# Fourteen modulation sums: ones as weights, the accumulator as the moving operand, and a column pick on VectorE

**Profiler page.** How to read it: one execution, slowest core, us unless ns; L and a number is a source line. 1 busy time by engine, 2 the same in 40 slices (tenths; PEclk the granted TensorE clock), 3 DMA queues, 4 the chain that set the end, 5 groups by cost and what they waited for, 6 DMA issues and landing times. The chain is left out here.

```text
span 2309.1 us, 24144 instructions
## 1 busy us (share of the span) xinstructions
PE 2169.5 (94%) x9884; PEld 1732.1 (75%) x9884; DVE 1020.2 (44%) x1449; ACT 700.1 (30%) x943; POOL 352.2 (15%) x279
## 2 busy tenths in 40 slices
PE   4999999999989999999999998998888999999998
PEld 4887788888767945577888887886555678888877
DVE  5656644544543245554232235334566342223243
ACT  2222322122233234423222232434333232222242
POOL 2203411001312000024000013001111111001120
PEclk8999799999989968899999997998788999999999
DMA  8654354654312200022323321321000322232230
GB/s 306 212 187 148 138 188 161 240 183 155 119 56 73 92 0 1 1 73 77 97 82 111 95 69 46 112 77 47 1 1 1 110 82 92 82 119 91 73 110 37
DMA packets 178718, 227.70 MB, mean 99 GB/s; under 512 B 5109, under 2 KB 162543, under 8 KB 178607
## 3 DMA queue, kind: packets, MB, share of 16 engines
q1 hardware_dynamic: 177008, 225.33, 29.5%
q10 hardware_dynamic: 1598, 0.82, 0.1%
HBM read 224.04 MB, written 2.10 MB: 98 GB/s over the span
## 5 line engine op out<-in xcount | busy, mean ns | idle before, releaser
L518 PE MATMUL bank<-operand_hi,w_hi 128*128 128x512 f32 x1704 | 674.3, 396 | 13.2 <-issue 7.8
L521 PE MATMUL bank<-operand_hi,w_lo 128*128 128x512 f32 x1704 | 671.9, 394 | 7.1 <-DVE w_lo L1461 7.1
L524 PE MATMUL bank<-operand_lo,w_hi 128*128 128x512 f32 x1704 | 671.9, 394 | 2.7 <-DVE operand_lo L1532 2.3
L1461 DVE TENSOR_TENSOR w_lo<-w_raw,w_hi 128x2048 fp32r<-128x2048 f32 (+2 forms) x170 | 368.7, 2170 | 616.3 <-ACT w_hi L1010 608.1
L518 PEld LDWEIGHTS bank<-operand_hi,w_hi 128*128 128x128 f32 x1704 | 325.3, 191 | 83.6 <-issue 14.4
L521 PEld LDWEIGHTS bank<-operand_hi,w_lo 128*128 128x128 f32 x1704 | 324.9, 191 | 77.6 <-DVE w_lo L1461 10.0
L1010 ACT ACTIVATE w_hi<-w_raw 128x2048 fp32r<-128x2048 f32 (+2 forms) x170 | 297.5, 1751 | 279.6 <-PE bank L524 166.7
L524 PEld LDWEIGHTS bank<-operand_lo,w_hi 128*128 128x128 f32 x1704 | 324.5, 190 | 75.4 <-DVE operand_lo L1532 5.5
L2129 POOL TENSOR_TENSOR hidden_lo<-scratch,hidden_hi 128x512 fp32r<-128x512 f32 x80 | 102.2, 1299 | 1017.7 <-DVE scratch L1619 809.0
L521 PE MATMUL bank<-hidden_hi,w_lo 128*128 128x512 f32 x624 | 243.2, 390 | 3.1 <-DVE w_lo L1461 3.1
L518 PE MATMUL bank<-hidden_hi,w_hi 128*128 128x512 f32 x624 | 244.8, 392 | 1.0 <-ACT w_hi L1010 1.0
(11 more groups left out here) (323 smaller groups left out, 2199.5 us busy)
## 6 DMA issues: line engine op xcount, KB each, us to landing
mod_raw<-in_w_ada_dram SPq DMA_DIRECT2D x42, 1024.0 KB, 5.5
w_raw<-in_ffn_w_gate_dram SPq DMA_DIRECT2D x22, 1024.0 KB, 5.4
w_raw<-in_ffn_w_up_dram SPq DMA_DIRECT2D x22, 1024.0 KB, 5.4
w_raw<-in_conv_w_in_dram SPq DMA_DIRECT2D x12, 1024.0 KB, 5.2
w_raw<-in_ffn_w_down_dram SPq DMA_DIRECT2D x16, 768.0 KB, 4.4
w_raw<-in_w_in_dram SPq DMA_DIRECT2D x12, 1024.0 KB, 5.3
w_raw<-in_w_gate_dram SPq DMA_DIRECT2D x11, 1024.0 KB, 5.3
w_raw<-in_w_up_dram SPq DMA_DIRECT2D x11, 1024.0 KB, 5.3
```

Source lines behind the costliest of these rows:

```text
L518: e.matmul(bank, wh[:, k, c], hi[k], start=first, stop=False)
L521: e.matmul(bank, wl[:, k, c], hi[k], start=False, stop=False)
L524: ins = e.matmul(bank, wh[:, k, c], lo[k], start=False, stop=stop and last)
L1461: e.tensor_tensor(w_lo[i % 2][:, 0:n], w_raw[i % 3][:, 0:n], w_hi[i % 2][:, 0:n].bitcast(F32), ALU.subtract).then_inc(*mark(lo_cut, "lo", i))
```

**Timings so far.**

- time, median of 3 (lowest, highest): 2314.71 us (2311.36, 2318.05)
- profiled execution: 2310.91 us
- its span: 2309.1 us
- TensorE matmul busy: 2169.5 us (94%)
- TensorE weight load busy: 1732.1 us (75%)
- VectorE busy: 1020.2 us (44%)
- ScalarE busy: 700.1 us (30%)
- GpSimd busy: 352.2 us (15%)
- TensorE busy, 100 to 200 us: 100.00 of 100 us, granted clock 1.00
- VectorE busy, 100 to 200 us: 63.82 of 100 us
- TensorE busy, 500 to 590 us: 90.00 of 90 us, granted clock 1.00
- VectorE busy, 500 to 590 us: 44.60 of 90 us

**Reference program.**

```
c_act = jax.nn.silu(c)                                   # (1, 1024)
for l in range(DEPTH):                                   # 2 layers
    sh1, sc1, g1, sh2, sc2, g2 = jnp.split(c_act @ w_ada[l] + b_ada[l], N_MOD, axis=-1)
    h = modulate(x, sh1, sc1)                            # x * (1 + scale) + shift
    ...
        kv_shift, kv_scale = jnp.split(silu(c) @ w_ada_kv + b_ada_kv, 2, axis=-1)
    ...
    x = layer_norm(DEEPNORM_ALPHA * x + g1 * y, ln1_g[l], ln1_b[l])
    h = modulate(x, sh2, sc2)
    y = swiglu(h, ...)
    x = layer_norm(DEEPNORM_ALPHA * x + g2 * y, ln2_g[l], ln2_b[l])
```

**Patch.** TensorE's eight matmuls with one moving column per segment (`m_acc` blocks as weights, a column of ones moving) become two with 512 moving columns (a 128x128 block of ones as weights, halves of `m_acc` moving), into banks 6 and 7. Every partition of a bank then holds all 512 sums. VectorE multiplies each bank, seen as four blocks of 128 columns, by the identity repeated four times, into `diag`, and reduces each block over its columns, which leaves on partition `p` the sum of column `p` of each block. The bias is added from there. From segment 5 on, the sum on TensorE waits until the first layer norm has centred its last tile.

```diff
-        mod_c = cols[:, 30 * DT:31 * DT]
+        mod_c, mod_cols = cols[:, 30 * DT:31 * DT], cols[:, 31 * DT:32 * DT]
...
             def mod_sum(seg):
-                for s in due(seen, ("mod_used", 4 * seg + 3), ("mods", seg - 1) if seg else ("vecs",), ("small",)):
-                    e.wait_ge(*s)
-                for j in range(DT):
-                    ins = e.matmul(B[7][:, j:j + 1], m_acc[seg % 2][:, j * P:(j + 1) * P], ones_col, start=True, stop=True)
+                for s in due(seen, ("mod_used", 4 * seg + 3), ("mods", seg - 1) if seg else ("vecs",), ("small",),
+                             ("centred", 0, DT - 1) if seg >= 5 else None):
+                    e.wait_ge(*s)
+                for half in range(2):
+                    ins = e.matmul(B[6 + half][:, :], ones, m_acc[seg % 2][:, half * S:(half + 1) * S], start=True, stop=True)
                 ins.then_inc(*mark(sums_full, "mod_sum", seg))
...
             def mod_add(seg):
                 name, layer, i = SEGS[seg]
                 c = COLUMN["b_ada"] + (layer * 6 + i) * DT if name == "w_ada" else COLUMN["b_ada_kv"] + i * DT
-                for s in due(seen, ("mod_sum", seg), ("vecs",)):
-                    e.wait_ge(*s)
-                e.tensor_tensor(mods[:, seg * DT:(seg + 1) * DT], B[7][:, 0:DT], vecs[:, c:c + DT], ALU.add).then_inc(
+                square_of = lambda ap: ap.rearrange("p (j q) -> p j q", j=TT)
+                for half in range(2):
+                    for s in due(seen, ("mod_sum", seg), ("mod_cols", seg, 0) if half else ("mods", seg - 1) if seg else ("vecs",)):
+                        e.wait_ge(*s)
+                    e.tensor_tensor(square_of(diag), square_of(B[6 + half][:, :]), ident.unsqueeze(1).to_broadcast((P, TT, P)), ALU.mult).then_inc(
+                        *mark(dve_mods, "mod_diag", seg, half))
+                    for s in due(seen, ("mod_diag", seg, half)):
+                        e.wait_ge(*s)
+                    e.tensor_reduce(mod_cols[:, half * TT:(half + 1) * TT], square_of(diag), mybir.AxisListType.X, ALU.add).then_inc(
+                        *mark(dve_mods, "mod_cols", seg, half))
+                for s in due(seen, ("mod_cols", seg, 1), ("vecs",)):
+                    e.wait_ge(*s)
+                e.tensor_tensor(mods[:, seg * DT:(seg + 1) * DT], mod_cols, vecs[:, c:c + DT], ALU.add).then_inc(
                     *mark(dve_mods, "mods", seg))
```

More of the change, by code:

```diff
@@ L108 @@
     matmul = transpose = activation = tensor_tensor = tensor_scalar = scalar_tensor_tensor = step
-    tensor_copy = memset = reciprocal = tensor_tensor_scan = tensor_tensor_reduce = step
+    tensor_copy = memset = reciprocal = tensor_tensor_scan = tensor_tensor_reduce = tensor_reduce = step
     dma_start = preload_act_table_set = wait_ge = then_inc = step
```

**After the run.** About level: a run takes 0.47% more time than it did.

The changed kernel took 2325.38 us (median, 2323.72 to 2327.3) against 2314.38 us for the one before: ratio 1.0047, 95% interval 1.003 to 1.0065. It is 11 us slower.

What follows compares the result with a forecast made beforehand. Up to 590 us the projections' matrix multiplications on TensorE were taken as the bound. Start 5.2, wait 7.3 and sums 0.5 gave +13 us on 2314.7: 2328 us predicted, between 2320 and 2335.

Steps and rivals of the forecast that it cites:

- The start: First two segments, before the first projection: VectorE's added sum work is exposed, 2 x 2.6 = +5.2 us.
- the reduction: VectorE's new column sums out of PSUM, two per segment: priced at 0.6 us each, like the 0.50 us row.
- The wait for bank 6: Segment 5, behind the first layer norm: the sum must wait for the last centring, +7.3 us net.
- The delay itself: First projection behind the first layer norm: starts at 260.0 instead of 250.89 us, 9.1 us late.
- the part that comes back: Behind segment 5's wait: operands and low weights ready, half-clock stretch partly passed, 1 to 2.5 us regained.
- TensorE's sums: All 14 segments: four 512-column passes for sixteen one-column passes, close to even, 0 to 1 us in all.
- The other eleven segments: Segments behind the start, forecast as twelve: VectorE's added 2.6 us each hides in its slack.
- the strongest rival: All segments: added VectorE work delays low cuts and banks; 7 to 9 us stay with eleven new-form segments; no chance given.
- The other side: Start and first layer norm: full clock some 10 us earlier, some 10 us back in each, near 2307 us; chance 0.03.

**Why the prediction was right.**

The forecast was 2328 us, slower by 13; it came out at 2325.38, slower by 11 (7 to 15 by the interval of the ratio), for the two reasons that were named. The main cause of the loss is where two new dependencies stand, not how much work was added: the first two segments' sums are picked by VectorE before the first projection can start, which put that start off by 5.7 us, and the sum behind the first layer norm waits for a PSUM bank, which cost 5.4 to 5.8 us. With the three segments concerned back in the old form, and eleven in the new one, the loss was gone (ratio 0.9998).

1. **The start: forecast 5.2 us, measured 5.7.** Before the first projection nothing covers VectorE: the column pick of segment 0 stands ahead of the last accumulations, that of segment 1 ahead of the operands. With segments 0 and 1 put back to the old form the first projection started at 41.97 us instead of 47.15, and the time fell by 5.4 us, from 2325.38 to 2319.97. Over all six profiles this start lay between 41.11 and 41.97 us in the old form and at 46.93 and 47.15 in the new one. The step that was a little small is the reduction, priced at 0.6 us by a tensor-scalar row of 0.50; it took 0.686, about the same as the product beside it (0.688), so that a segment's pick took 2.75 us, not 2.6. The Trainium skill ("VectorE: DVE Perf Modes", section "The perf-mode tier table (the rule you actually need)") lists a reduction and an f32 product of two tensors both at one element a cycle, and an f32 tensor-scalar operation within SBUF at up to twice that rate. The trace agrees: 0.686 and 0.688 against 0.504 us for 512 columns.

2. **The wait for bank 6: forecast 7.3 us, measured 5.4 to 5.8.** What ends the wait was foreseen: TensorE idled 8.76 us until the last centring of the layer norm. It was needed only because half of the sums moved into a bank that the layer norm still read. The size is read between two marks on TensorE, from the spread of the layer norm to the first matmul of the next layer norm's mean: 360.3 us with the whole change and 360.7 with the start put back, against 354.9 in both kernels in which segment 5 had the old form and no wait. (The original kernel took 355.6; the 0.6 less is what the cheaper sums save, see 3.) Added alone to the kernel before, this wait made it 7.2 us slower (ratio 1.0037, 1.0024 to 1.005), with no other work changed: there the projection started its second pass 9.1 us later behind the spread than before (14.8 against 5.7 us), and 1.9 us came back, as forecast. The delay itself was forecast right: 9.1 us, and in the changed kernel the second pass of the projection started 8.8 us late beyond the 5.55 us carried in from the start (265.85 against 251.47). What was sized too small, for the new form of the sum, is the part that comes back, forecast at 1 to 2.5 us and measured at 3.3. The rows before, then those of the same passes after:

```profile
251.47 0.63 PE L521 MATMUL bank<-operand_hi,w_lo 128*128 128x512 f32 x1
256.16 0.44 PE L518 MATMUL bank<-operand_hi,w_hi 128*128 128x512 f32 x1
264.37 0.39 PE L518 MATMUL bank<-operand_hi,w_hi 128*128 128x512 f32 x1
265.69 0.50 PE L521 MATMUL bank<-operand_hi,w_lo 128*128 128x512 f32 x1 [0.93 <-DVE w_lo L1461]
...
265.85 0.40 PE L522 MATMUL bank<-operand_hi,w_lo 128*128 128x512 f32 x1
268.35 0.39 PE L519 MATMUL bank<-operand_hi,w_hi 128*128 128x512 f32 x1
276.51 0.39 PE L519 MATMUL bank<-operand_hi,w_hi 128*128 128x512 f32 x1
276.74 0.39 PE L522 MATMUL bank<-operand_hi,w_lo 128*128 128x512 f32 x1
```

   The eleven distances between passes that followed at half clock before (251.47 to 256.16, 4.7 us) now took 2.5, and the 1.3 us between two passes at 264.37 and 265.69, in which TensorE had waited for low weights, became 0.2. Together 2.2 + 1.1 = 3.3 us. The two are coupled: in all three kernels without the wait TensorE resumed 19.94 us behind the spread, when VectorE had the low weights ready, although the pass ahead had started 18.6 us behind the spread in one of them and 19.0 in the other two, where the clock had returned later. There a clock that returns sooner would have brought nothing.

3. **TensorE's sums: forecast 0 to +1 us, measured slightly negative.** At full clock, from the last pass ahead of a sum to the third pass behind it, it took 2.41 us (140.03 to 142.44) against 2.49 before (134.34 to 136.83). The 354.9 us above against 355.6 before say the same: 0.6 us less over the eight segments summed in that stretch in the new form. So sixteen one-column passes cost about the same as four of 512 columns. The profile lists sixteen weight loads of 0.19 us beside the former and four beside the latter; that these loads are what the small passes cost is likely, but no run separates it.

4. **The other eleven segments: forecast hidden, and hidden.** With segments 0, 1 and 5 in the old form and eleven in the new one, 30.2 us of new work stayed on VectorE and the ratio was 0.9998 (0.9988 to 1.0008). This settles the strongest rival, that the extra VectorE time delays low weights and banks everywhere.

5. **The other side, that long moving operands bring back TensorE's clock and the time falls to 2307.** The time went the other way, but a small effect of this kind may exist at the layer norm. Behind an idle stretch of 8.76 us, TensorE was back at full clock 3.7 and 4.3 us behind the start of a sum of 512-column passes (265.85, 261.98), and 7.4 us behind the start of a sum of one-column passes (264.61). The wait with the one-column sum cost 7.2 us between the two marks of point 2, the wait with the 512-column sum 5.4 and 5.8: 1.5 to 1.9 us, once. At the start nothing of the kind shows: the full clock came 6.7 to 8.4 us behind the first projection in the four profiles with the old form there, and 6.8 and 7.5 us behind it in the two with the new form. That spread of 1.7 us among kernels that run the same instructions there is why three profiles at the layer norm do not settle it.

The terms fit the whole, within their intervals. 4.4 us are left when the start is put back (2.3 to 6.5), 6.9 when segment 5 is (4.2 to 9.7), and 11 with both in. The two errors of size, 0.5 us too little at the start and 1.5 to 1.9 too much for the wait, partly cancel, and part of the closeness of 13 to 11 is due to that.

The two profiled executions are further apart at their end, 12.7 us, than where the first feed-forward part is done, 10.3 us. That is not part of the cause: behind that point all kernels run the same instructions, and their profiles took between 1707.8 us (the one before) and 1713.8 us for it. The profiled execution of the kernel before was itself 3.5 us under that kernel's median.

A rival form was not run: both halves of the sum through bank 7, one after the other, which would need no wait for bank 6. What it would cost is open.

**What to carry to other kernels.**

Work for an engine that is idle a third of the time is free only where something else runs meanwhile: look for the segments of a repeated step that stand before the first matrix product or right behind a synchronisation point, and price those alone. A second PSUM bank for a side product is a new dependency on whoever still reads that bank; here one wait for a bank (5.4 to 5.8 us) cost as much as all exposed arithmetic (5.7 us). When a wait moves a busy stretch later, count what that stretch no longer waits for, and its clock, before taking the whole delay as the loss.

**What the runs showed that was not expected.**

- Behind the same idle stretch of 8.76 us, TensorE returned to full clock sooner when the first work was a sum in 512-column passes (3.7 and 4.3 us behind its start, two profiles) than when it was a sum in sixteen one-column passes (7.4 us, one profile). At the start of the kernel the form of the sum made no such difference, and there the moment moved by 1.7 us between kernels with the same instructions, so this stays an observation.
- The sum over partitions costs TensorE about the same in both forms, 1.7 us at full clock, so that the choice between them is made by what the reader of the result has to do: 0.16 us of VectorE before, 2.9 us after.
- Without the new wait, when the full clock returned behind the layer norm made no difference: in all three such profiles TensorE waited for low weights until 19.94 us behind the spread, whether it had got there 18.6 or 19.0 us behind it.
